# Keeping channels on partitions from input to output in a hybrid decoder layer, with w_down stationary and the sample carried along

### Which function is being tuned?

```python
def lru_group(u, gate, conv_prev, h0, ...):
    uc = causal_depthwise_conv(u, conv_prev, conv_w, conv_b)      # 4 taps
    r = sigmoid(block_diag(uc, w_a, b_a)); i = sigmoid(block_diag(uc, w_x, b_x))
    log_a = -8 * r * softplus(-lam); a = exp(log_a)
    h = scan(h = a * h + sqrt(1 - a * a) * (i * uc))
    return h * gelu(gate)

def layer(x):                       # prompt: BATCH 4 x SEQ 8192; sample: 32 x 4 tokens with caches
    xn = rmsnorm(x, norm_mix)
    u, gate, q, k, v = split(xn @ w_in)                           # 1024 -> 5 x 512
    y_lru = lru_group(u, gate, ...)
    y_att = dilated_attention(q, k, v)   # 8 heads of 64; (window, dilation) (128,1), (512,4), (2048,16)
    y = concat(rmsnorm(y_lru, out_norm_lru), rmsnorm(y_att, out_norm_attn))
    x = x + y @ w_out
    z = rmsnorm(x, norm_ffn)
    return x + (silu(z @ w_gate) * (z @ w_up)) @ w_down           # 1024 -> 2816 -> 1024
y_prompt, y_sample = rmsnorm(layer(x), norm_final)
# further outputs: last 3 conv inputs, last LRU state, last 2048 keys and values, and those of the sample
```

### What was edited?

The whole kernel is rewritten around one layout. `x`, the weights and the caches come from the host with channels on the partitions (keys transposed, weights in 128x128 tiles), and the outputs go back in it. No tile is turned on TensorE any more. The sum of squares of a norm is a product with a matrix of constants (`ones_d`, `ones_h`), which leaves the sum on every partition; 1/sqrt is Ln and Exp on ScalarE. The first norm's factor is not applied to `x` but to what the projection gives. A late sub-tile has 32 such products of 512 columns; the 64 turnings of 128x128 go, and so does the second computation of `k` from n = 12 on. w_down is stationary: an output tile of 128 channels takes 22 products, and all 22 of one stand at each change of head pair, the next 22 are spread over the units of the pair. Scores run two units ahead of values. In the halo `thr`, `wu` and `xn` have two buffers, and the scan of n - 1 is issued in the step of n. The 16 sample tokens have no stage of their own: their projections come at n = 3, their attention at n = 4 to 7, their out projection in DB of 7, and their feed-forward part uses the tiles of n = 15, one 16-column product beside each 512-column one. The feed-forward weights are cast by copies from HBM to HBM.

```diff
 def groups(n):
+    u, q, k, v, g = ([(kind, j) for j in range(4)] for kind in "uqkvg")
+    if n < 4:
+        return u
+    if n < 8:
+        return u + k + v
+    if n == 8:
+        return u + k + v + q + g
+    return u + q + k + v + g
...
+    xs = din("xs", [16, 128, 8, SUB])
+    w_in = din("w_in", [20, 128, 8, 128])
+    wax = din("wax", [128, 8, 128])
+    w_out = din("w_out", [128, 8, D])
+    w_ffn = din("w_ffn", [66, 128, 1024])
...
+def thr_of(n):
+    return view(mem_o, 0, [128, 4, SUB]) if n < 8 and n % 2 else view(mem_t, 0, [128, 4, SUB])
+def wu_of(n):
+    return view(mem_o, 8192, [128, 4, SUB]) if n < 8 and n % 2 else view(mem_w, 0, [128, 4, SUB])
+def xn_of(n):
+    return xn_b if n < 8 and n % 2 else xn
...
+def pe_xs(pe, n, i):
+    b = xbank(n)
+    if i == 0:
+        if 0 < n <= 8:
+            pe.wait_ge(*act_x.at(n - 1, "ln"))
+            if n - 1 >= 4:
+                pe.wait_ge(*dve_proj.at(n - 1, "rv"))
+        elif n == 10:
+            pe.wait_ge(*act_x.at(9, "ln"))
+        elif n > 10:
+            pe.wait_ge(*act_ffn.at(n - 3, "ln2"))
+    pe.wait_ge(*act_x.at(n, "sq", i))
+    for k in range(2):
+        m = pe.matmul(bank(b), lhsT=ones_d[:], rhs=xsq(n, i)[:, k, :], start=(i == 0 and k == 0), stop=(i == 3 and k == 1))
+    m.then_inc(*pe_x.on(n, i))
...
+def act_rstd(act, n):
...
+    act.activation(out=r, in_=bank(xbank(n)), func=AF.Ln, bias=eps_t[:, 0:1]).then_inc(*act_x.on(n, "ln"))
+    act.wait_ge(*act_x.at(n, "ln"))
+    act.activation(out=r, in_=r, func=AF.Exp, scale=-0.5).then_inc(*act_x.on(n, "r"))
...
+def pe_norm_a(pe, n):
+    pe.wait_ge(*dve_att.at(n, "y", 3, 1))
+    pe.wait_ge(*pool_mix.at(n, "ya", 2))
+    pe.wait_ge(*act_mix.at(n, "ya3"))
+    for c in range(4):
+        m = pe.matmul(bank(6), lhsT=ones_h[:], rhs=ysq[:, 4 + c, :], start=(c == 0), stop=(c == 3))
+    m.then_inc(*pe_mix.on(n, "ya"))
...
+    dve.tensor_tensor(out=u_main[:, c, 3:3 + SUB], in0=bank(pbank(n, "u", c)), in1=rs_of(n), op=ALU.mult).then_inc(*dve_proj.on(n, "u", c))
...
 def pe_AC(pe, n):
+    m = n + 1
+    if n == LAST:
+        pe_norm_l(pe, n)
+        pe_x2s(pe, n - 1, 7)
+        pe_norm_a(pe, n)
+        for d in range(8):
+            pe_out(pe, n, d)
+            if d >= 2:
+                pe_x1s(pe, n, d - 2)
+        pe_x1s(pe, n, 6)
+        pe_x1s(pe, n, 7)
+        return
+    pe_group(pe, m, "u", 0)
+    pe_norm_l(pe, n)
+    pe_group(pe, m, "u", 1)
+    if n > 8:
+        pe_x2s(pe, n - 1, 7)
+    pe_group(pe, m, "u", 2)
+    pe_norm_a(pe, n)
+    pe_group(pe, m, "u", 3)
+    pe_rv(pe, m)
+    for j in range(4):
+        pe_group(pe, m, "q", j)
+    for j in range(4):
+        pe_out(pe, n, 2 * j)
+        if j > 0:
+            pe_x1s(pe, n, 2 * j - 2)
+        pe_group(pe, m, "k", j)
+        pe_out(pe, n, 2 * j + 1)
+        if j > 0:
+            pe_x1s(pe, n, 2 * j - 1)
+    pe_group(pe, m, "v", 0)
+    pe_x1s(pe, n, 6)
+    pe_x1s(pe, n, 7)
+    for j in range(1, 4):
+        pe_group(pe, m, "v", j)
+    for j in range(4):
+        pe_group(pe, m, "g", j)
+def pe_GU(pe, n):
+    for f in range(NFF):
+        for w in "gu":
+            k = 20 + 2 * f + (w == "u")
+            pe.wait_ge(*arrived(n, k))
+            if f == 0 and w == "g":
+                pe.wait_ge(*dve_mix.at(n, "xn2", 7))
+                if n < LAST:
+                    pe.wait_ge(*dve_proj.at(n + 1, "rv"))
+            if f >= 2:
+                (pe.wait_ge(*act_ffn.at(n, "sg", f - 2)) if w == "g" else pe.wait_ge(*dve_ffn.at(n, "h", f - 2)))
+            for kc in range(8):
+                m = pe.matmul(bank(gu_bank(f, w)), lhsT=ring[:, slot_of(n, k), kc, :], rhs=xn2[:, kc, :], start=(kc == 0), stop=(kc == 7))
+                if n == LAST:
+                    m = pe.matmul(bank(2 + (w == "u"))[:, f * 16:f * 16 + 16], lhsT=ring[:, slot_of(n, k), kc, :], rhs=xn2_s[:, kc, :], start=(kc == 0), stop=(kc == 7))
+            m.then_inc(*pe_ffn.on(n, w, f))
+        if f in (3, 5, 7, 9) and n < LAST:
+            pe_gate(pe, n + 1, (f - 3) // 2)
+        if f in (8, 10, 15, 17) and n + 2 <= LAST:
+            pe_xs(pe, n + 2, (8, 10, 15, 17).index(f))
+def pe_down(pe, n, d, f0, f1):
+    for f in range(f0, f1):
+        b = d * NFF + f
+        i, j = b // 8, b % 8
+        k = 64 + i
+        if j == 0:
+            pe.wait_ge(*arrived(n, k))
+        if d == 0 and f in (0, NFF - 1):
+            pe.wait_ge(*dve_ffn.at(n, "h", NFF - 2 if f == 0 else NFF - 1))
+            if n == LAST and f == 0:
+                pe.wait_ge(*dve_smp.at("hmid"))
+        if f == 0 and d > 0 and (n < LAST or d >= 2):
+            pe.wait_ge(*dve_ffn.at(n, "add", d - (2 if n == LAST else 1)))
+        m = pe.matmul(bank(dbank(n, d)), lhsT=ring[:, slot_of(n, k), j, :], rhs=hmid[:, f, :], start=(f == 0), stop=(f == NFF - 1))
+        if n == LAST:
+            m = pe.matmul(bank(3)[:, 384 + d * 16:400 + d * 16], lhsT=ring[:, slot_of(n, k), j, :], rhs=hmid_s[:, f, :], start=(f == 0), stop=(f == NFF - 1))
+        if f == NFF - 1:
+            m.then_inc(*pe_ffn.on(n, "chunk", d))
+        elif j == 7:
+            m.then_inc(*pe_ffn.on(n, "tile", i))
...
+def pe_DB(pe, n):
+    if n == LAST:
+        for d in range(8):
+            pe_down(pe, n, d, 0, NFF)
+            if d > 0:
+                pe_x2s(pe, n, d - 1)
+        pe_x2s(pe, n, 7)
+        pe.wait_ge(*dve_smp.at("x2q"))
+        for kc in range(8):
+            m = pe.matmul(bank(5)[:, 0:16], lhsT=ones_d[:], rhs=f_x2q[:, kc, :], start=(kc == 0), stop=(kc == 7))
+        m.then_inc(*pe_smp.on("x2s"))
         return
     m = n + 1
+    old = n >= 8
+    pe_scores(pe, m, 0)
+    pe_scores(pe, m, 1)
+    if old:
+        pe_down(pe, n, 0, 0, NFF)
     for g in range(NU):
+        c, u = g // UNITS, g % UNITS
+        if g + 2 < NU:
+            pe_scores(pe, m, g + 2)
+        if old:
+            if u == 0 and g > 0:
+                pe_down(pe, n, 2 * c, 0, NFF)
+            elif u > 0:
+                f0 = (0, 4, 8, 12, 16, 19, 22)
+                pe_down(pe, n, 2 * c + 1, f0[u - 1], f0[u])
+            done = {2: 0, 8: 1, 9: 2, 15: 3, 16: 4, 22: 5, 23: 6}
+            if g in done:
+                pe_x2s(pe, n, done[g])
+        elif 1 <= g <= 4:
+            pe_xs(pe, 9, g - 1)
+        elif g == 6:
+            pe_smp_norm(pe)
+        elif g == 11:
+            pe_smp_out(pe)
+        elif g == 16:
+            pe_smp_norm1(pe)
+        pe_values(pe, m, g)
...
+def pe_step(pe, n):
+    after = groups(n)[4:]
+    for j in range(4):
+        pe_group(pe, n, "u", j)
+    if n >= 4:
+        pe_rv(pe, n)
+    if n == 3:
+        pe_smp_proj(pe)
+    for c in range(4):
+        pe_gate(pe, n, c)
+        if n < 8:
+            pe_xs(pe, n + 1, c)
+        for kind, j in after[2 * c:2 * c + 2]:
+            pe_group(pe, n, kind, j)
+        if 4 <= n < 8:
+            p = 4 * (n - 4) + c
+            if p == 0:
+                pe_smp_gates(pe)
+                pe_smp_new(pe)
+            if p == 1:
+                pe_smp_new_values(pe)
+            pe_smp_scores(pe, p)
+            if p > 0:
+                pe_smp_values(pe, p - 1)
+    if n == 2:
+        pe_smp_ssq(pe)
+    if n == 8:
+        pe_smp_values(pe, 15)
+    for kind, j in after[8:]:
+        pe_group(pe, n, kind, j)
...
+def dve_step(dve, n):
+    dve_u(dve, n, 0)
+    dve_u(dve, n, 1)
+    if n >= 4:
+        dve_rv(dve, n)
+        dve_valid(dve, n)
+    dve_u(dve, n, 2)
     dve_conv(dve, n, 0)
+    dve_u(dve, n, 3)
     dve_conv(dve, n, 1)
+    if n == 3:
+        dve_smp_proj(dve)
+    for c in range(4):
+        if n >= 4:
+            dve_k(dve, n, c)
+        dve_w(dve, n, c)
+        if 4 <= n < 8 and (n > 4 or c > 0):
+            dve_smp_mask(dve, 4 * (n - 4) + c - 1)
+        if n == 8 and c == 0:
+            dve_smp_mask(dve, 15)
+        if n == 4:
+            if c == 0:
+                dve_smp_new(dve)
+            if c == 3:
+                dve_smp_gates(dve)
+        if c < 2:
+            dve_conv(dve, n, 2 + c)
     dve_carry(dve, n)
+    if n == 8:
+        for c in range(4):
+            dve_bx(dve, 7, c)
...
+def pool_ffn_cast(pool, n):
+    for i in range(*FCASTS.get(n, (0, 0))):
+        c = [a <= i < b for a, b in FCAST].index(True)
+        pool.dma_start(out=wf_s[2 * i:2 * i + 2].rearrange("a p x -> (a p) x"), in_=w_ffn[2 * i:2 * i + 2].rearrange("a p x -> (a p) x")).then_inc(*fc_in[c].on(i))
...
+xs = np.zeros((16, 128, 8, SUB), f32)
+src = xp[b] if half == 1 else xp[b, :TOK]
+ns = src.shape[0] // SUB
+xs[16 - ns:] = src.reshape(ns, SUB, 8, 128).transpose(0, 3, 2, 1)
...
```

More of the change, by code:

```diff
@@ L18 @@
 NFF = 22
-DIN = 2560
 TOK = 4096
@@ L95, in _consts @@
-    c["msmp"] = ms.reshape(128, 36).astype(ml_dtypes.bfloat16)
-    return c
-def groups(n):
[L101 to L111, removed]
+            dist = 2048 + i - (1536 + 128 * b + np.arange(128))
@@ new lines, in _masks @@
```

(166 more changed lines are left out.)

2358 lines of the change are left out of this document (1068 added, 1290 removed).

### What did one profiled run look like?

One profiled execution on the slowest core, in us unless ns is written; L12 is line 12 of the kernel. 1 busy time (PEld: TensorE's weight loads), 2 busy tenths in 40 slices (PEclk: granted clock), 3 DMA queues, 4 the chain that ended last, 5 costly groups with the idle time before them and its releaser, 6 DMA issues.

```text
span 2820.1 us, 39189 instructions; the slowest of 8 cores (2788.7 to 2820.1 us)
## 1 busy us (share of the span) xinstructions
PE 2009.2 (71%) x12531; PEld 989.0 (35%) x12734; DVE 1204.6 (43%) x1839; ACT 969.9 (34%) x1455; POOL 476.3 (17%) x731
## 2 busy tenths in 40 slices
PE   1222444465897898799798878978897888679764
PEld 0111121223443444444343343434343433334432
DVE  1555555444444444353454444445324533342121
ACT  1344334435334433424332441344133323412110
POOL 2446443101100100010011011011101110030310
PEclk9555666675898999999899999989986999889775
DMA  5557657211372354265146325624441453274636
GB/s 113 146 160 211 176 167 193 69 50 45 81 197 77 110 180 127 65 198 161 39 130 199 112 79 150 194 61 130 151 142 43 134 165 110 68 212 143 187 101 216
DMA packets 173295, 373.18 MB, mean 132 GB/s; under 512 B 29382, under 2 KB 35398, under 8 KB 173098
## 3 DMA queue, kind: packets, MB, share of 16 engines
q1 hardware_dynamic: 142666, 282.96, 34.5%
q0 software_dynamic: 30432, 87.71, 11.3%
HBM read 324.79 MB, written 57.32 MB: 135 GB/s over the span
## 4 chain that ended last, share of the span: by engine, by line
PE 52%; DVE 14%; issue 11%; ACT 11%; DMA 7%; POOL 2%; SPq 1%; DVEq 0%; ACTq 0%; POOLq 0%; another core or an unknown queue 0%
PE psum L805 20%; PE psum L647 10%; PE psum L829 7%; PE psum L755 4%; ACT mem_g L1154 3%; DVE mem_w L1270 3%; PE psum L718 2%; PE psum L639 2%; DVE mem_w L1300 2%; DMA mem_r<-wu_s 2%; ACT mem_t L1026 2%; PE psum L693 2%; DMA o_vwin<-mem_x 2%; DVE mem_w L1298 1%; DVE mem_q L1444 1%
## 5 line engine op out<-in xcount | busy, mean ns | idle before, releaser
L805 PE MATMUL psum<-mem_g,mem_r 128*128 128x512 bf16 (+1 forms) x3104 | 643.3, 361 | 36.9 <-DMA mem_r<-wg_s 12.4
L805 PEld LDWEIGHTS psum<-mem_g,mem_r 128*128 128x128 bf16 x3168 | 289.7, 100 | 374.3 <-issue 83.6
L829 PE MATMUL psum<-mem_r,mem_g 128*128 128x512 bf16 (+1 forms) x1371 | 391.9, 426 | 34.2 <-DVE mem_g L1339 12.1
L1154 ACT ACTIVATE mem_g<-psum 128x1024 bf16<-128x1024 f32 x224 | 229.3, 1024 | 405.2 <-PE psum L693 378.3
L1426 DVE TENSOR_TENSOR mem_g<-mem_q,psum 128x512 bf16<-128x512 f32 (+1 forms) x198 | 124.2, 629 | 444.0 <-PE psum L805 442.7
L1117 ACT ACTIVATE mem_q<-psum 128x512 f32<-128x512 f32 (+1 forms) x198 | 109.2, 551 | 493.8 <-PE psum L805 463.6
L647 PE MATMUL psum<-xnT,mem_r 128*128 128x512 bf16 (+1 forms) x995 | 204.6, 354 | 13.5 <-DVE mem_q L1226 11.1
L829 PEld LDWEIGHTS psum<-mem_r,mem_g 128*128 128x128 bf16 (+1 forms) x1452 | 146.5, 108 | 187.7 <-issue 99.2
L668 PE MATMUL psum<-mem_u,Wa_bd 128*128 128x512 bf16 x57 | 27.1, 475 | 253.3 <-DVE mem_w L1282 226.9
L1454 DVE TENSOR_TENSOR mem_g<-mem_g,mxa 128x1024 bf16<-128x1024 bf16 x128 | 94.4, 741 | 236.8 <-ACT mem_g L1154 236.7
L714 PE MATMUL psum<-mem_g,mem_kv 128*128 128x128 bf16 x512 | 58.3, 284 | 129.5 <-DVE mem_q L1444 89.9
(11 more groups left out here) (188 smaller groups left out, 2690.5 us busy)
## 6 DMA issues: line engine op xcount, KB each, us to landing
mem_r<-wg_s SPq DMA_DIRECT2D x198, 256.0 KB, 4.0
mem_r<-wu_s SPq DMA_DIRECT2D x198, 256.0 KB, 3.7
mem_r<-wd_s SPq DMA_DIRECT2D x198, 256.0 KB, 2.7
mem_r<-wi_s SPq DMA_DIRECT2D x160, 256.0 KB, 3.6
mem_x<-xs SPq DMA_DIRECT2D x46, 512.0 KB, 4.4
mem_g<-xs SPq DMA_DIRECT2D x32, 512.0 KB, 7.1
o_y<-mem_g SPq DMA_DIRECT2D x32, 512.0 KB, 3.7
mem_q<-xs SPq DMA_DIRECT2D x18, 512.0 KB, 4.7
```

What stands on the lines that cost most here:

```text
L805: m = pe.matmul(bank(b0 + (w == "u"))[:, 0:NT], lhsT=ring[:, slot_of(n, k), kc, :], rhs=xn2T[:, kc, 0:NT], start=(kc == 0), stop=(kc == 7))
L829: m = pe.matmul(bank(Q(n) + blk)[0:bs, :], lhsT=hmid[:, f, blk * bs:(blk + 1) * bs], rhs=wd[:, (f % 2) * 512:(f % 2 + 1) * 512], start=(f ...
L1154: act.activation(out=E[g % 3], in_=bank(P(n), 2), func=AF.Exp, scale=0.125).then_inc(*act_att.on(m, "exp", g))
```

### What were the times without the change?

| | |
|---|---|
| time, median of 3 | 2799.01 us (2798.54 to 2800.18) |
| span of the profiled execution | 2820.1 us on the slowest core (2788.7 to 2820.1) |
| PE busy | 2009.2 us, 71% |
| PE weight load busy | 989.0 us, 35% |
| DVE busy | 1204.6 us, 43% |
| ACT busy | 969.9 us, 34% |
| POOL busy | 476.3 us, 17% |
| HBM read and written | 324.79 MB and 57.32 MB |

### What was expected?

The prediction took the halo as bound by its chain, not an engine, and the periods' gain as waits. 2799 less 200 (halo), 100 (seven periods) and 125 us (end) gave 2374, stated as 2380 us, range 2260 to 2510 us.

### Faster or slower?

The edit saved 23.2% of the run time.

The kernel takes 2149.79 us (median; 2147.32 to 2150.82) in place of 2798.78 us on the same chip: a ratio of 0.7685, 95% interval 0.7674 to 0.7696, 649 us less.

A forecast was written before the change was run, and what follows sets the result against it.

The forecast's parts named there:

- the halo: Up to the first gate product: two buffers and late scan, nine steps of about 45 us for 65, 200 us saved.
- The direction: Whole kernel: chances given were faster 0.95, same 0.01, slower 0.04.
- 14 us a period: Late sub-tiles: waits gained, 15 us a period with new stalls counted in, taken as 100 us in seven periods.
- two rows of waits: Late sub-tiles: 89.9 us at head-pair changes and 32.0 us at first projection groups, 15 us a period to gain.
- new stalls: Late sub-tiles: stalls expected at the norms, leaving a gain of 14 us a period.
- a risk of a denser PE: About 1500 us of PE work: clock held at 0.81, wide products 0.26 us, adding some 250 us.
- The row of 32.0 us: Late sub-tiles: PE's waits at the first groups of the projection, counted among the 15 us a period gained.
- Norms as products: Each period: 32 norm products add 7 us; dropped turnings, second k and short sums give back about that or more.
- The end: From the last sub-tile's first gate product: 299 us become 174 us, so 125 us are saved.
- Two rates: Last stretch: 528 narrow products at 0.043 us (23 us), and about 35 us of norms and stores.
- its way to the other side: Halo stays at 775 us, casting copies filling DMA; clock 0.81 adds some 250 us, ending near 2825 us; slower 0.04.

### Why the time fell by 649 us and not by 419

The forecast was 2380 us: 200 us saved in the halo (the stretch up to the first gate product), 100 us in seven periods of a late sub-tile (each from the first gate product of one sub-tile to that of the next), 125 us from the last sub-tile's gate products on. Measured are 187, 303.5 and 150 us. The direction was right, and so was it that waits are what a period gains. The step that failed is the size of that gain: 14 us a period were forecast, and 43 us were measured (31 us at n = 8 and 9, 47 us at n = 10 to 13, 54 us in the last one).

**The main cause.** TensorE is the engine that bounds a late sub-tile, and it was idle for 31 to 38 us of every 235 to 253 us, mostly in the attention; after the change it is idle for 6 to 8 us of 204 to 206, and the new order of the attention is what keeps it fed. With the new layout but the old order of the attention (w_down spread evenly over the units, the steps of the attention, and ahead of the scores; scores one unit ahead; VectorE's product of a head pair late) the kernel took 2312.8 us; in this layout the order alone is worth 163 us of the 649, the largest single part that was taken apart here. The whole group of w_down at a change of head pair is 62 us of that (2212.2 us without it). The other 101 us are the scores two units ahead, w_down behind them, and the earlier product, which no run took apart. The changed kernel has a trace of the same thing in itself: in the attention of n = 8, where there is no w_down to put between, TensorE still waits 3.3 us at each change of head pair.

**Where the 14 us went wrong.** They were two rows of waits, 89.9 us at the changes of head pair and 32.0 us ahead of projections, divided by eight sub-tiles (15 us), less new stalls, with the work of TensorE taken as nearly unchanged. Over the seven periods TensorE's idle time fell by 201 us, where 15 us a period are 107, and its busy time by 102 us, where next to nothing was counted.

- It took one row for the whole of a wait. The same view has more waits of PE ahead of values, for VectorE's masks: ahead of the first values of a pair (L714) and ahead of the others (L718).

```profile
PE psum L714 <- DVE mem_g L1451: 39.6, 16, 3.3
...
PE psum L718 <- DVE mem_g L1454: 29.6, 53, 3.1
...
PE psum L718 <- DVE mem_g L1457: 12.3, 27, 0.9
```

  Summed over a period, PE was idle for 21 us ahead of values; after the change for none.
- It took a low clock as a risk of a denser PE, and left out what the clock costs behind a wait. Three stretches of the attention in the kernel before (core 2), then three of the changed kernel (PE, PEld, DVE, ACT, POOL, PEclk, DMA share, GB/s):

```profile
1090.00:1110.00 20.00, 12.99 (x79) 6.08 (x77) 14.13 (x16) 10.49 (x13) 4.06 (x3) 0.74 0.25 67
1110.00:1130.00 20.00, 14.33 (x126) 7.52 (x126) 8.24 (x12) 7.96 (x9) 2.03 (x2) 0.83 0.18 53
1130.00:1150.00 20.00, 15.82 (x141) 7.90 (x138) 7.10 (x11) 8.98 (x10) 0.36 (x1) 0.91 0.23 65
```

```profile
870.00:890.00 20.00, 19.85 (x182) 11.04 (x181) 11.02 (x14) 15.00 (x20) 3.44 (x3) 1.00 0.31 90
890.00:910.00 20.00, 18.38 (x181) 10.62 (x179) 16.41 (x22) 14.73 (x20) 8.55 (x7) 1.00 0.29 88
910.00:930.00 20.00, 19.70 (x199) 11.56 (x198) 15.02 (x21) 10.59 (x13) 8.13 (x6) 1.00 0.21 56
```

  With PE busy for 13 to 16 of 20 us the mean granted clock of a stretch was 0.74 to 0.91, that is, a part of it at the lower level of 1.2 GHz; with PE busy for 18 to 20 us it was 1.00, 2.4 GHz throughout. The same values products then took 0.056 us in place of 0.075 to 0.11, and the w_down products 0.233 in place of 0.252 us: with scores and out projection 10 to 12 us of a period. So a wait cost more than its own length. It is seen in the old layout too: with w_down behind the scores the first values products of a pair came down from 0.105 to 0.063 us each. How busy PE is does not settle the clock by itself: with the new layout and the old order a stretch with PE busy for 18.09 us had 0.85. Nor is the risk refuted. Core 0 of the kernel before stood at a granted clock of 0.81 from 2024 to 2118 us with PE busy for 89 of these 94 us, and its period took 275 us where core 2 took 256; no core of the profiled execution of the changed kernel shows it, and what brings it on stays open. The Trainium skill, page "TensorE: Matmul & The Clock Gate", section "A second HAM failure mode: psum-queue depth-cycling", tells of a kernel whose short idles between groups of 512-column products make the clock swing between half and full, so that throughput suffers although the median product lasts as long as ever. The trace agrees: a w_down product has a median duration of 379 ns in both kernels, while over the seven periods the mean is 417 ns before (core 2) and 380 ns after.
- The second computation of k, from n = 12 on, shows both costs. With that part left out of the kernel before (v kept its products and its stores), the four periods that hold it fell by 14.7 us each and the time by 50 us. 6.9 us of the 14.7 are its products. VectorE had waited 11.7 us a period for a staging buffer until its store had landed, and PE behind it: 3.4 us are idle time, and 4.4 us are other products that came faster. The row of 32.0 us, which the forecast took for the first groups of a projection and spread over all sub-tiles, is this wait: it stands ahead of the products of k and v into that buffer (L639), 7.4 us in each of these four periods.

**Norms as products** cost what was said: 32 wide products and the small ones of a period take 7.9 us of PE, where the turnings and the small sums of before took 4.5. At 0.216 us each these products run as fast as any other. The Trainium skill, page "TensorE: Matmul & The Clock Gate", section "Back-to-back issue gap", gives 512/2.4 + 2.5 ns, 216 ns, as the isolated gap from one product to the next at the full clock. The trace agrees. The Trainium skill also states, in that section, about 131 ns for sustained pairs of weight load and 512-column product; here no stretch of such pairs at full clock has more than 95 in 20 us, 0.21 us each, and the measurement decides.

**The layout by itself.** With the new layout and the old order of the attention a period of n = 8 or 9 took 225.8 us in place of 234.9, 9 us less. The old layout with a part of the new order (w_down between scores and values, five steps of it at a change) took 224.8 us, 10 us less. The whole change gives 204.0 us, 31 us less, more than the two together. The likely reason is the banks: a moving w_down writes four banks at once, which leaves one pair of banks for scores, and with that part of the order PE then waited 7.6 us a period for ScalarE ahead of scores. With w_down stationary one bank holds its output, the scores have two pairs, and they can run two units ahead. That was read from kernel and trace; the scores two units ahead were not run alone.

**The halo** was forecast nearly right in size, 200 us against 187. It was said that two buffers and the late scan take its chain apart; with the scan put back to the end of its own step the kernel took 2229.2 us, so the late scan is 79 us of it. The other 108 us (the buffers, one tap less on VectorE, no copies of turned tiles) were not taken apart. The 187 us are what is left after a loss that was not foreseen, the changed kernel's one long stall of 38 us, below. Without it some 225 us would have been saved, so that the sum came so near is in part luck.

**The end** was forecast 25 us too small. Two rates were too dear: the 16-column products cost 0.02 us each beside a wide one (w_gate and w_up of the last sub-tile take 87.7 us with 352 of them, 79.1 us without them in the sub-tile before; about 3 us of low clock in the one and 3 us of gate products and their waits in the other cancel), not the 0.043 us read from a stretch in which PE stood at a clock of 0.50; and norms and stores came to about 20 us, not 35.

What stays open: the parts measured alone are 163 (order), 79 (late scan) and 50 us (second k). The other 357 us were read from the two traces and not by runs: mostly the sample's own stage, the rest of the halo, and what the layout takes from the waits of a period. The products for the norms take 3.4 us a period more than turnings and small sums did, so nothing of it is time of TensorE saved on turning tiles.

### What carries over to other kernels?

Sum the idle time of the bounding engine over one period, whatever its rows name, before pricing a change by one row; and add what the clock loses behind each wait. Filler work hides a chain only if it stands after the instruction that starts the chain and before the one that waits for its end: 20 products a change ahead of the scores, in place of 8, hid nothing (2846.9 us, 1.3% more than the kernel before); the same behind the scores, with the other w_down steps, made the kernel before 2.8% faster (2722 us). Choose the stationary operand also by how many banks its outputs hold open, because free banks are what lets the next unit start early; what that is worth alone no run here shows.

### What did the runs show that was not expected?

The changed kernel has one stall of 38.1 us in its first out projection. The stretch (all engines, PEclk, DMA share, GB/s) and VectorE's wait:

```profile
520.00:540.00 20.00, 1.62 (x8) 0.53 (x6) 0.00 (x0) 0.00 (x0) 0.00 (x0) 0.67 1.02 119
```

```profile
DVE mem_g L1511 <- DMA mem_g<-xs: 41.7, 1, 41.7
```

VectorE waited 41.7 us for the residual tile, 256 KB, with the DMA engines full at 119 GB/s; in the stretch from 580 to 600 us they moved 246 GB/s at a share of 0.72. Of the engines' time from 500 to 570 us the queue of the casting copies from HBM to HBM takes 71.7% (packets, MB, share):

```profile
q0 software_dynamic: 352, 5.77, 71.7%
q1 hardware_dynamic: 1728, 3.15, 15.3%
```

The eleven copies of w_down are issued just ahead of it, from 498 to 503 us, and the first w_down product starts at 665.1 us. That those copies are the cause is read from the queues and was not tried. The forecast had casting copies that fill the DMA engines as its way to the other side, with the halo left at 775 us; if they are the cause, it cost 38 us.
